# Four of the eleven parts of a head's choice of experts, moved behind the last dot products of the head ahead

**Trace summary.** One profiled execution on the slowest core, in us unless ns is written; L12 is line 12 of the kernel. 1 busy time (PEld: TensorE's weight loads), 2 busy tenths in 40 slices (PEclk: granted clock), 3 DMA queues, 4 the chain that ended last, 5 costly groups with the idle time before them and its releaser, 6 DMA issues.

```text
span 1115.0 us, 10117 instructions
## 1 busy us (share of the span) xinstructions
PE 865.3 (78%) x3007; PEld 317.8 (29%) x3007; DVE 752.2 (67%) x1708; ACT 101.4 (9%) x320; POOL 627.3 (56%) x608
## 2 busy tenths in 40 slices
PE   2899994788698783987888777777777777777776
PEld 0565633344422373322232111111111111111111
DVE  2368888444575698876675867777886767776754
ACT  0111111461100120000000000000000000000000
POOL 0045557930000037777677677777677777777672
PEclk9899996688798987899999899999999999999999
DMA  9989999689999459999999999999999999999995
GB/s 323 388 265 378 387 393 390 247 337 334 341 319 366 160 206 407 395 410 406 390 408 410 409 410 408 409 410 409 410 410 410 409 409 410 409 409 410 408 404 210
DMA packets 141612, 413.21 MB, mean 371 GB/s; under 512 B 14891, under 2 KB 21968, under 8 KB 138452
## 3 DMA queue, kind: packets, MB, share of 16 engines
q0 software_dynamic: 76608, 278.97, 63.2%
q1 hardware_dynamic: 49828, 110.13, 27.3%
q10 hardware_dynamic: 15122, 23.47, 6.0%
HBM read 406.18 MB, written 6.37 MB: 370 GB/s over the span
## 4 chain that ended last, share of the span: by engine, by line
DMA 42%; POOL 19%; PE 11%; DVE 10%; issue 9%; SPq 6%; ACT 2%; ACTq 0%; POOLq 0%; DVEq 0%; PEldq 0%
DMA ring<-in_expert_v,vidx 17%; POOL ring L582 16%; DMA ring<-in_expert_u,idx 14%; DMA ring<-in_cache_k 7%; PE bank L647 5%; PE bank L644 4%; SPq L460 4%; DMA ring<-in_w_ada 3%; DMA ring<-in_cache_v 2%; DVE ring L1905 2%; SPq L455 2%; DVE ra L1564 1%; POOL ht L548 1%; POOL mod L546 1%; PE bank L655 1%
## 5 line engine op out<-in xcount | busy, mean ns | idle before, releaser
L647 PE MATMUL bank<-ring,mix 128*32 128x512 f32 (+1 forms) x1088 | 462.0, 605 | 128.8 <-DMA ring<-in_expert_v,vidx 120.4
L1905 DVE CUSTOM_DVE_ANT_0 ring<-ring,bank 128x1024 f32<-128x1024 f32 x256 | 311.6, 1219 | 170.1 <-DMA ring<-in_expert_u,idx 168.2
L582 POOL DMA_INDIRECT ring<-in_expert_u,idx x264 | 250.5, 949 | 106.9 <-issue 64.1
L582 POOL DMA_INDIRECT ring<-in_expert_v,vidx x256 | 243.2, 950 | 83.9 <-issue 60.8
L647 PEld LDWEIGHTS bank<-ring,mix 128*32 128x32 f32 (+1 forms) x1088 | 89.2, 110 | 466.1 <-DMA ring<-in_expert_v,vidx 287.4
L538 POOL TENSOR_TENSOR ra<-ra 128x1024 f32<-128x1024 f32 x32 | 75.0, 2346 | 85.9 <-DVE ra L1564 85.9
L526 POOL TENSOR_TENSOR small<-small 128x1 f32<-128x1 f32 (+1 forms) x9 | 6.0, 669 | 170.3 <-DVE small L1815 144.1
L644 PE MATMUL bank<-ht,ring 128*128 128x264 f32 (+2 forms) x448 | 94.6, 376 | 4.6 <-DVE w L1554 2.6
L1564 DVE TENSOR_TENSOR ra<-ring,bank 128x2048 f32<-128x2048 f32 x32 | 73.1, 2287 | 34.4 <-PE bank L644 19.6
L644 PE MATMUL bank<-ring,ht 128*128 128x512 f32 (+1 forms) x240 | 85.6, 638 | 2.6 <-ACT ht L1380 1.5
L644 PEld LDWEIGHTS bank<-ht,ring 128*128 128x128 f32 x448 | 80.6, 205 | 18.3 <-issue 4.8
(11 more groups left out here) (334 smaller groups left out, 740.8 us busy)
## 6 DMA issues: line engine op xcount, KB each, us to landing
ring<-in_cache_k SPq DMA_DIRECT2D x128, 256.0 KB, 8.9
ring<-in_cache_v SPq DMA_DIRECT2D x128, 256.0 KB, 5.6
ring<-in_w_ada SPq DMA_DIRECT2D x10, 2048.0 KB, 10.3
ring<-in_w_in ACTq DMA_DIRECT2D x5, 2048.0 KB, 14.8
ring<-in_expert_u,idx POOLq DMA_INDIRECT x264, 13.1
ring<-in_w_in SPq DMA_DIRECT2D x2, 2048.0 KB, 20.5
ring<-in_w_ada ACTq DMA_DIRECT2D x2, 2048.0 KB, 10.8
ring<-in_w_out SPq DMA_DIRECT2D x2, 2048.0 KB, 11.9
```

The lines of the kernel that those rows point to most:

```text
L582: nc.gpsimd.indirect_dma_start(ring_t[:, to:to + DM], None, table, bass.IndirectOffsetOnAxis(index[:, at:at + 1], 0)).then_inc(sems(f"{rin ...
L647: return nc.tensor.matmul(out, lhsT, rhs, start=False, stop=False, skip_group_check=True)
L1905: E.op(v.tensor_tensor_reduce(out=u, in0=u, in1=h2, scale=1.0, scalar=0.0, op0=ALU.mult, op1=ALU.add, accum_out=w[:, k:k + 1]), "u_slot_free")
```

**Starting point.**

| what | value |
|---|---|
| time, median of three runs | 1117.96 us |
| the profiled execution: its own time, its span | 1116.8 us, 1115.0 us |
| DVE, POOL, PE busy over the span | 67%, 56%, 78% |
| first and last gather issued in the mixer | about 410 us, about 1090 us |
| GpSimd's issue of one gather, busy | 0.95 us (L582, x520) |
| GpSimd's waits for indexes (L1876) in the mixer | 17.7 us in 9 waits, the longest 3.5 |

**Task.**

```python
def peer_rows(h, w_query, sub_keys, expert_u, expert_v):
    qry = (h @ w_query).reshape(R, PEER_HEADS, 2, PEER_KEY_DIM // 2)
    half = einsum('rpsd,snd->rpsn', qry, sub_keys)
    half_s, half_i = lax.top_k(half, PEER_TOPK)
    cand_s = half_s[:, :, 0, :, None] + half_s[:, :, 1, None, :]
    cand_i = half_i[:, :, 0, :, None] * N_KEYS + half_i[:, :, 1, None, :]
    best_s, best_j = lax.top_k(cand_s, PEER_TOPK)      # cand_* flattened to 256
    idx = jnp.take_along_axis(cand_i, best_j, axis=-1)
    g = jax.nn.softmax(best_s, axis=-1)
    act = gelu(einsum('rd,rpkd->rpk', h, expert_u[idx]))
    return einsum('rpk,rpkd->rd', g * act, expert_v[idx])
```

**Patch.** Parts 0 to 3 of the choice of head n+2 now stand behind dot products 12 to 15 of head n, from n = 0 on. Parts 4 to 10 of head n+1 stand behind dot products 0 to 6 of head n.

```diff
-            TOPK_PARTS = 11
+            TOPK_PARTS, TOPK_EARLY = 11, 4
...
-                    if 0 < n < LAST and k < TOPK_PARTS:
-                        topk(n + 1, k)
+                    if k >= PK - TOPK_EARLY and n + 2 <= LAST:
+                        topk(n + 2, k - (PK - TOPK_EARLY))
+                    if 0 < n < LAST and k < TOPK_PARTS - TOPK_EARLY:
+                        topk(n + 1, k + TOPK_EARLY)
```

**Outcome.** The edit hardly moved the run time (+0.24%).

The change makes the kernel slower by a little: 1120.91 us (median of 22 runs, 1117.39 to 1126.59) against 1118.94 us for the kernel before in the same session (22 runs, 1114.29 to 1122.4). The ratio is 1.0024 with a 95% interval of 1.0013 to 1.0035, so +2.7 us, between +1.5 and +3.9.

A forecast was written before the change was run, and what follows sets the result against it. The prediction took the DMA engines to bound the kernel from the first gather of expert rows to the last. It summed 1117.96 + 1.6 (head 0) - 0.3 (earlier indexes) = 1119.3 us, range 1117.0 to 1121.2 us.

The forecast's parts named there:

- The DMA engines bound the mixer, and the parts behind later heads' dot products cost nothing.: First to last gather of expert rows: DMA engines bound the kernel; later heads have DVE time to spare, parts cost nothing.
- In head 0 the last dot products follow each other without room, and four parts there delay the weights by 2.1 us.: Head 0, 436.55 to 440.38 us: dot products every 1.28 us; four parts behind them make the weights 2.1 us later.
- GpSimd's wait for the first value slot grows from 2.3 to 4.4 us.: Head 0, at 452.86 us: GpSimd's wait for the first freed value slot goes from 2.29 to about 4.4 us.
- Of the 2.1 us, 1.6 are lost.: Behind head 0's wait: a longer pause on a drained DMA queue is mostly lost, 1.6 us of the 2.1.
- Earlier indexes are worth 0.3 us.: Whole run: indexes ready four dot products sooner remove most of GpSimd's waits for them, winning 0.3 us.
- the strongest way to a faster end: Every head: waits for indexes leave the queue thin; removing them wins back the dips too, 1115.5 us.
- no change within 0.2%: Whole kernel: time stays within 0.2% of before, chance 0.62; slower by over 0.2% 0.28, faster 0.10.

**Why the prediction was wrong.**

The main cause of the slowdown lies in the first head. There the change delays the weights of head 0 by 2.2 us, so the first value slot comes free later, GpSimd waits 4.67 us for it instead of 2.29, and the DMA engines, which bound the kernel, run short of work: from 450 to 470 us they lost 3.7 us instead of 1.0. With the change taken back in head 0 alone the kernel took 0.9993 of the time before (0.9979 to 1.0008), against 1.0024 (1.0013 to 1.0035) for the whole change.

The prediction's steps, one by one:

- *The DMA engines bound the mixer, and the parts behind later heads' dot products cost nothing.* Right. With the change everywhere but in head 0 TensorE waited for the weights of heads 1 to 15 as long as with the whole change (27.3 us in all), and nothing was lost.
- *In head 0 the last dot products follow each other without room, and four parts there delay the weights by 2.1 us.* Right: 2.2 us.
- *GpSimd's wait for the first value slot grows from 2.3 to 4.4 us.* Nearly right: 4.67 us.
- *Of the 2.1 us, 1.6 are lost.* This term was too small, and it is where the prediction failed. The DMA lost 2.7 us more for a pause 2.4 us longer. The times from issue to landing say why: 7.4 us in the median ahead of the pause (8.0 for the last gathers) and 6.0 us behind it, so the queue could bridge some 1.4 to 2.0 us. A pause of the old length used that up, and of what goes beyond nothing was absorbed. GpSimd also can't catch up: it issues a gather every 1.24 us, and the DMA moves one (0.524 MB at 410 GB/s) in 1.28 us. On top, the earlier parts slowed the issue of the next two gathers (1.31 and 1.44 us instead of 0.94). The trace before had the times to landing too (7.1 us in the median ahead of its pause, 5.9 to 6.3 behind it); I read the dip behind the old pause, but not these.
- *Earlier indexes are worth 0.3 us.* About right: 0.4 us, near 1060 us. No working stood behind the 0.3, so that it came so near is luck. The waits for indexes, 17.7 us in 9, went, and all but that 0.4 us had been bridged by a queue some 6 to 8 us deep. So the strongest way to a faster end, that these waits leave the queue thin in every head, did not come.

The sum would then be 2.7 - 0.4 = +2.3 us, which fits the timed +2.7 (1.5 to 3.9); I had +1.3 us and called "no change within 0.2%" the likeliest. The mechanism was right, and so was the likelier direction of a change, slower; the size of one term was not.

That the value slot carries the delay rests on the traces more than on times. When TensorE's clearing of the sums was moved out of the way in the changed kernel, GpSimd's wait fell to 0.65 us, the dip vanished, and the mixer took 689.7 us from the first gather to the clearing for the sample rows, against 692.9 with the change and 689.6 before. The time of the whole kernel, 1.0007 (0.9989 to 1.0025), tells neither way. With needless VectorE work of 5.05 us ahead of head 0's weights in the kernel before, the DMA lost 6.2 us and the ratio was 1.0032 (1.0020 to 1.0045). With the clearing moved out of the way beside it, the loss was 2.0 us and the ratio 1.0013 (0.9997 to 1.0029), intervals that overlap.

Open is why a pause of 2.0 to 2.4 us, with head 0 as it was, cost 1.0 us of DMA in the profile before and less than 0.1 us in two others: it lies at the edge of what the queue holds. Measured against those two, the change lost 3.7 us and not 2.7. Open is also how much the change in head 0 costs by itself in time: alone it gave 1.0011 (0.9998 to 1.0024).

**What to carry to other kernels.**

Where the DMA sets the time, ask of every added delay how much of it reaches the engine that issues, and how deep the queue is at that moment: time from issue to landing, less the same time when the queue has nothing to spare. A wait of 4.67 us in the first head, where the queue held 1.4 to 2.0 us, lost 3.7 us of DMA; one of 4.42 us in the same execution, at 785.74 us, where it held some 10, lost nothing. A needless 5 us ahead of the weights cost 3.6 us in the first head and nothing in six later heads, mostly because free value slots kept it from GpSimd. A change that helps every pass of a loop should be looked at in the first pass by itself, where slots and queue are not yet filled. Look also at when the queue fills: here it stayed short through the first two heads, and grew deep while a load of 2 MB shared the DMA engines.

**What the runs showed of the hardware that was not expected.**

- A gather of 128 rows of 4 KB, issued when all gathers before it had landed, needed 4.4 us from issue to landing (in the run with needless work ahead of head 0's weights); of this GpSimd was busy for 0.94 us. With gathers following each other every 1.24 us and the DMA at 411 GB/s it was 6.1 to 6.4 us (kernel before, 470 to 480 us). The Trainium skill ("DMA: Bandwidth & Descriptors", Anatomy of one DMA) gives a fixed 2.0 us plus the bytes at 436 GB/s for a DMA issued by GpSimd, from which one would estimate 3.2 us here; the trace does not agree, and the measured 4.4 us decides.
- In the kernel after, GpSimd took 1.31 and 1.44 us instead of 0.94 to issue a gather when the issue began during a 128x512 VectorE operation (452.39 and 454.01 us, operations of 0.69 us from 452.21 and 453.95).
- The four clearing matmuls took 3.77 us when they followed an idle stretch of TensorE of 18.9 us, with a granted clock of 0.50 (1.2 GHz) from 444 to 449 us. Issued right behind other matmuls, at a granted clock of 1.00 (2.4 GHz), they took 1.98 us. The halved clock thus added 1.8 us to the chain from weights to the first free slot, and moving the matmuls took all 3.77 us out of it.
